# Gate and up of fourteen of sixteen experts: rows stationary and weights moving, half of the contraction in three f32r passes

## The chip, the cores and the metric

The kernel runs on one core of a Trainium2 chip. Of the core's engines five matter here: TensorE (matrix products, PE in the rows; PEld is its weight load), VectorE (DVE), ScalarE (ACT), GpSimd (POOL) and SyncE (SP), which here mostly issues DMA transfers. Each engine works through its own queue in order; engines meet by semaphores. The metric is the device time of one launch in microseconds, lower is better.

## The reference

One step of a one-layer streaming encoder on 576 tokens (512 of a new stream, 64 of a running one), with D = 1024. After a mixer (trailing-window pooling beside differential attention) comes the part that is changed, a hierarchical mixture of 16 experts of inner width 256. Each token picks one of four groups and two experts in it.

```
x = x + concat([pool_out, attn_out]) @ w_out
h2 = rmsnorm(x, g_ffn)
...                                   # routing: combine[t, e], two experts per token
for e in range(N_EXPERTS):
    he = jax.nn.silu(h2 @ w_gate[e]) * (h2 @ w_up[e])
    moe = moe + combine[..., e:e + 1] * (he @ w_down[e])
x = x + moe
y = rmsnorm(x, g_final)
```

All inputs and outputs are f32. Weights of gate, up and down are 1 MB each per expert.

## The kernel before, in words

The first 246 of 434 us do the mixer, the output projection and the routing. Then comes a loop over the experts; a pass is what the engines do for one expert, and up to 128 tokens (CAP) go to each. An overflow path for further tokens is not taken with these inputs.

**Data.** GpSimd gathers the tokens' rows of h2 by index from DRAM (`gather_h2`, L702), three experts ahead. TensorE transposes them (`transpose_rows`, L1191) into PSUM, ScalarE evicts them in eight pieces with the gain g_ffn into `xT` (`rows_out`, L1592). The weights lie in a ring of four slots; SyncE loads gate and up of expert i+4 (L477, L481) when gate and up of expert i are done (`up_full`), and down of expert i+3 (L485) when down of expert i-1 is done. One semaphore per slot, `ring_loaded`, counts 16 for each of the three loads, so 48 mean that all of an expert's weights are there. The slots lie in buffers that the rows call ring, region_a (two slots) and region_w: experts 3, 7, 11 and 15 are in region_w.

**Gate and up** (`gate_up`, L1197 to L1203). The weights are stationary: 32 products of a 128x128 block with 128 rows moving, in f32, for which the profile shows two records each, 64 in all. The result has the inner width on the partitions.

**Down** (`down_split`, L1212 to L1224) works in f32r: each operand x is split into hi, its f32r rounding, and lo, the rounded remainder x - hi, and three passes give hi·hi + hi·lo + lo·hi. ScalarE makes the weights' hi (`wd_his`, L1606), VectorE their lo (`wd_los`, L2158), in place in the ring slot. In a pass TensorE does gate and up of expert i, the transposes of expert i+1, the token lists of a later expert, and down of expert i-1.

**ScalarE** per pass: the square sum of a row set that is complete (from expert 6 on, L1619), `silu` (L1613), eight `rows_out`, `wd_his` of the next expert.

**VectorE** per pass: the product of silu and up with its hi and lo (L2151 to L2153), the token lists (L2144, L2145), the one-hot matrix of a later expert (L2035), from expert 6 on the final normalisation of finished rows (a reciprocal root in small steps, L2174 to L2179, and L2184), the weighted add of down's result to the gathered accumulator (`add_rows`, L2168), and `wd_los` of the next expert.

**GpSimd** per pass issues the indirect transfers: gather of h2, stores of finished rows (from expert 6 on), store and gather of the accumulator (L702, L707).

The order on every engine is that of the program text. The three lines that carry the waits named below:

```
sp.wait_ge(up_full, i + 1); load_gate_up(i % RING, expert_at(i + RING))       # SyncE, pass i
pe.wait_ge(ring_loaded[u], it * 48 + 48)                                      # TensorE, ahead of gate and up
act.wait_ge(ring_loaded[i % RING], 48 * (i // RING + 1))                      # ScalarE, ahead of wd_his
```

## Time and profile before

| | us |
|---|---|
| median of 3 runs | 437.52 (434.93 to 439.68) |
| profiled execution | 435.72 |
| its span | 433.6 |
| TensorE busy in the span | 413.9 (95%) |
| VectorE busy | 273.2 (63%) |
| ScalarE busy | 197.8 (46%) |
| GpSimd busy | 126.3 (29%) |

The rows come from the profiled execution, whose span is counted from its first to its last instruction; the 2.1 us beside it lie around the span. Busy time of an engine does not count branches, semaphores and the issue of transfers. What matters for a single pass is which wait ends last in it, not the average over the span.

### The profile page before, as it was taken

What the parts mean: (1) busy time and instruction counts of PE and PEld (TensorE: products, weight loads), DVE (VectorE), ACT (ScalarE), POOL (GpSimd) and SP (SyncE); (2) the same over time, 40 slices, a digit from 0 to 9 for tenths busy, and PEclk for the clock granted to TensorE, in tenths of its full rate; (3) what the DMA queues carried; (4) which work ended last, traced back from release to release, by engine and by line L of the source; (5) the groups of instructions that cost most, each with busy time, mean ns of one, the idle gap of its engine ahead of it and who ended that gap; (6) DMA issues with size and microseconds to landing.
All of it is one profiled execution on the core that took longest, in us unless ns stands there. A gap on an engine that the chain in (4) does not pass through costs nothing.

```text
span 433.6 us, 7776 instructions
## 1 busy us (share of the span) xinstructions
PE 413.9 (95%) x2919; PEld 364.1 (84%) x2919; DVE 273.2 (63%) x655; ACT 197.8 (46%) x485; POOL 126.3 (29%) x209
## 2 busy tenths in 40 slices
PE   6899999999999999999999999999989999999991
PEld 3687999997876886788887799999989999999981
DVE  2756430805759898635346898755566777776974
ACT  5566230705565766332222734444544555555632
POOL 2012000200034325151000323333334555554443
PEclk9999999999999999999999999999999999999997
DMA  7951704406000049923223789899999989986121
GB/s 250 323 182 50 231 2 135 169 2 202 2 1 3 0 155 418 373 97 147 97 98 129 245 322 421 335 403 379 355 339 341 374 332 386 364 321 251 59 89 47
DMA packets 32073, 91.36 MB, mean 211 GB/s; under 512 B 11200, under 2 KB 11712, under 8 KB 27942
## 3 DMA queue, kind: packets, MB, share of 16 engines
q1 hardware_dynamic: 20790, 71.97, 44.4%
q0 software_dynamic: 11248, 18.93, 12.3%
q8 instruction: 21, 0.34, 0.4%
q14 instruction: 14, 0.11, 0.1%
HBM read 86.38 MB, written 26.01 MB: 259 GB/s over the span
## 4 chain that ended last, share of the span: by engine, by line
PE 78%; DMA 7%; DVE 6%; ACT 4%; issue 3%; POOL 0%; SPq 0%; DVEq 0%; ACTq 0%; POOLq 0%
PE ps L1201 23%; PE ps L829 10%; PE ps L831 9%; PE ps L830 9%; DMA region_w<-in_w_down 5%; PE ps L1218 3%; PE ps L1219 3%; PE ps L1223 3%; PE ps L1194 3%; PE ps L993 2%; PE ps L1135 2%; PE ps L958 2%; DMA region_x<-in_x_prompt 1%; PE ps L976 1%; PE ps L1122 1%
## 5 line engine op out<-in xcount | busy, mean ns | idle before, releaser
L1201 PEld LDWEIGHTS ps<-region_p,region_a 128*128 128x128 f32 x512 | 58.3, 192 | 1.0 <-DVE region_p L2042 0.4
L1201 PE MATMUL ps<-region_p,region_a 128*128 128x128 f32 x512 | 58.5, 275 | 0.0
L831 PE MATMUL ps<-region_a_r,region_w_r 128*128 128x288 f32 x192 | 56.5, 295 | 0.0
L829 PE MATMUL ps<-region_a_r,ring_r 128*128 128x288 f32 x128 | 40.6, 317 | 0.0
L830 PE MATMUL ps<-region_a_r,ring_r 128*128 128x288 f32 x128 | 37.7, 295 | 0.0
L831 PEld LDWEIGHTS ps<-region_a_r,region_w_r 128*128 128x128 f32 x192 | 36.0, 188 | 0.0
L1592 ACT ACTIVATE region_p<-ps,gffn_sb 128x128 f32<-128x128 f32 x116 | 31.6, 384 | 7.7 <-PE ps L1194 7.7
L1613 ACT ACTIVATE region_t<-ps 128x256 f32<-128x256 f32 x16 | 6.1, 384 | 57.8 <-PE ps L1201 57.8
L1201 PEld LDWEIGHTS ps<-region_p,region_w 128*128 128x128 f32 x256 | 29.1, 192 | 1.8 <-issue 1.6
L702 POOL DMA_INDIRECT region_x<-h_rows,lists x13 | 16.7, 1283 | 47.3 <-DVE slot_w L2145 47.3
L1201 PE MATMUL ps<-region_p,region_w 128*128 128x128 f32 x256 | 29.3, 275 | 1.2 <-DMA region_w<-in_w_down 1.2
L829 PEld LDWEIGHTS ps<-region_a_r,ring_r 128*128 128x128 f32 x128 | 24.1, 188 | 6.8 <-issue 3.3
L1201 PEld LDWEIGHTS ps<-region_p,ring 128*128 128x128 f32 x256 | 29.1, 192 | 0.8 <-DVE region_p L2064 0.5
L1201 PE MATMUL ps<-region_p,ring 128*128 128x128 f32 x256 | 29.3, 276 | 0.4 <-DVE region_p L2064 0.4
L2151 DVE TENSOR_TENSOR region_t_r<-region_t,ps 128x256 fp32r<-128x256 f32 x16 | 6.7, 418 | 33.7 <-ACT region_t L1613 33.7
L2168 DVE SCALAR_TENSOR_TENSOR mix<-ps,slot_w,mix 128x1024 f32<-128x1024 f32 x15 | 19.2, 1281 | 10.6 <-PE ps L1223 6.3
L1783 DVE TENSOR_SCALAR region_q<-ps 128x288 f32<-128x288 f32 x8 | 3.7, 457 | 34.0 <-PE ps L831 34.0
L830 PE MATMUL ps<-region_w_r,mix_r 128*128 128x512 f32 x64 | 25.0, 391 | 0.0
L1218 PE MATMUL ps<-region_q_r,region_t_r 128*128 128x512 f32 x60 | 24.7, 411 | 0.0
L830 PEld LDWEIGHTS ps<-region_a_r,ring_r 128*128 128x128 f32 x128 | 24.1, 188 | 0.0
L1453 ACT ACTIVATE region_p<-ps,negm 128x128 f32<-128x128 f32 (+4 forms) x40 | 20.8, 528 | 5.8 <-DVE negm L1815 5.8
L707 POOL DMA_INDIRECT out_y_prompt<-region_x,lists x12 | 12.0, 1004 | 34.1 <-DVE region_x L2184 31.0
(365 smaller groups left out, 1020.1 us busy)
## 6 DMA issues: line engine op xcount, KB each, us to landing
region_a<-in_w_gate SPq DMA_DIRECT2D x8, 1024.0 KB, 9.3
region_a<-in_w_up SPq DMA_DIRECT2D x8, 1024.0 KB, 17.5
region_a<-in_w_down SPq DMA_DIRECT2D x8, 1024.0 KB, 18.5
region_w<-in_w_in SPq DMA_DIRECT2D x2, 2048.0 KB, 10.1
region_w<-in_w_out SPq DMA_DIRECT2D x2, 2048.0 KB, 7.9
ring<-in_w_gate SPq DMA_DIRECT2D x4, 1024.0 KB, 8.6
ring<-in_w_up SPq DMA_DIRECT2D x4, 1024.0 KB, 17.2
ring<-in_w_down SPq DMA_DIRECT2D x4, 1024.0 KB, 13.2
```

Of the source, the lines that this page charges most:

```text
L702: pool.indirect_dma_start(out=dst, out_offset=None, in_=src, in_offset=bass.IndirectOffsetOnAxis(ap=at, axis=0), bounds_check=bound[n], oo ...
L829: pe.matmul(out, lhs_hi, rhs_hi, start=first, stop=False)
L830: pe.matmul(out, lhs_hi, rhs_lo, start=False, stop=False)
L831: return pe.matmul(out, lhs_lo, rhs_hi, start=False, stop=last)
L1194: ins = pe.transpose(ps[:, k // 4, (k % 4) * P:(k % 4 + 1) * P], src[:, k, :], ident[:, :])
L1201: ins = pe.matmul(ps[:, 2 + b, (first + c) * P:(first + c + 1) * P], w[:, k, c * P:(c + 1) * P], xT[:, b, k, :], start=(k == 0), stop=(k = ...
L1218: pe.matmul(ps[:, bank + half, :], he_hi[:, b, c, :], w_hi[:, c, n], start=(c == 0), stop=False)
L1219: pe.matmul(ps[:, bank + half, :], he_hi[:, b, c, :], wd_lo[u][:, c, n], start=False, stop=False)
L1223: ins = pe.matmul(ps[:, bank + half, :], he_lo[:, b, c, :], w_hi[:, c, n], start=False, stop=(c == FC - 1))
L1453: ins = act.activation(prob[0:m, n % 2, c, 0:w], ps[0:m, 2 * (n % 2) + c, 0:w], ACT.Exp, bias=negm[0:m, n % 2, c:c + 1], scale=-1.0, accum ...
L1592: return act.activation(xT[:, b, k, :], ps[:, k // 4, (k % 4) * P:(k % 4 + 1) * P], ACT.Copy, scale=gffn_sb[:, k:k + 1])
L2168: dve.scalar_tensor_tensor(acc, ps[:, bank:bank + 2, :], slot_w[:, w:w + 1], acc, ALU.mult, ALU.add).then_inc(added, 1)
```

## The change

For experts 1 to 14, gate and up are computed the other way round: the rows `xT` are stationary and the weights move, 256 columns at a time, so the result has the tokens on the partitions. Of the eight chunks of the contraction (128 each), chunks 4 to 7 stay f32 products, and chunks 0 to 3 (NF = 4) are done as three f32r passes. That needs:

- hi and lo of the rows' first four chunks: hi by ScalarE's eviction itself, lo by VectorE from PSUM (`rows_lo`, four operations);
- hi and lo of the first half of the gate and up weights: hi by two copies of ScalarE (`gu_his`, two passes ahead), lo of gate and half of up by VectorE (`gu_los`), the other half of up by GpSimd (`gu_lo_part`, POOL_FROM = 512);
- the product of silu and up transposed for down: two transposes between the halves of the down product before it (`transpose_he`), hi by ScalarE, lo by VectorE (`he_hi_out`, `he_lo_out`), in place of two of VectorE's three operations on that product.

GpSimd also takes one of the two lo halves of the down weights of experts 1 to 13 (`wd_lo_half`). The load of g_final moves from SyncE's pass 2 to its pass 4, the counting of overflowing tokens from VectorE's passes 0 and 1 to 2 and 3, and some semaphores are merged. Experts 0 and 15 keep the old form. The diff, cut to its core (semaphore names and the waits that merely got a new name are left out):

```diff
+NF = 4
+POOL_FROM = 512
...
+ring_r = [ring0_r[:, :], region_a_r[:, 0:6144], region_a_r[:, 6144:12288], region_w_r[:, 0:6144]]
+wgu_sb = [r[:, 0:2 * WB].rearrange("p (a k f) -> p a k f", a=2, k=KC) for r in ring]
+wgu_part = [[r[:, a * WB:a * WB + NF * FE] for a in range(2)] for r in ring]
+wgu_lo = [[r[:, a * WB:a * WB + NF * FE] for a in range(2)] for r in ring_r]
+wgu_hi = [[region_v_r[:, 0:NF * FE], region_v_r[:, 2304:2304 + NF * FE]],
+          [region_w_r[:, 6144:6144 + NF * FE], region_w_r[:, 7168:7168 + NF * FE]]]
+xT_hi = region_p_r[:, :].rearrange("p (b k s) -> p b k s", b=2, k=KC)
...
+xT_lo = w_hi_extra[:, :].rearrange("p (b k s) -> p b k s", b=2, k=4)
...
-        if i == 2:
+        if i == 4:
             sp.wait_ge(routed, 1)
-            sp.dma_start(gfin, g_final.rearrange("(a d) -> a d", a=1).to_broadcast([P, D])).then_inc(gfin_loaded, 16)
+            sp.dma_start(gfin, g_final.rearrange("(a d) -> a d", a=1).to_broadcast([P, D])).then_inc(gains_loaded, 16)
...
+    def wd_lo_half(i):
+        pool.wait_ge(wd_hi_ready, FC * i + 2)
+        pool.tensor_tensor(wd_lo[i % RING][:, 1, :], wd_sb[i % RING][:, 1, :], wd_hi(i)[:, 1, :].bitcast(F32),
+                           ALU.subtract).then_inc(lo_by_pool, 1)
...
+    def gu_lo_part(i):
+        r = slice(POOL_FROM, NF * FE)
+        pool.wait_ge(gu_hi_ready, 2 * i)
+        pool.tensor_tensor(wgu_lo[i % RING][1][:, r], wgu_part[i % RING][1][:, r], wgu_hi[i % 2][1][:, r].bitcast(F32),
+                           ALU.subtract).then_inc(lo_by_pool, 1)
...
+        if 1 <= i + 1 <= E - 3:
+            wd_lo_half(i + 1)
+        if POOL_FROM < NF * FE and 3 <= i + 2 < E - 1:
+            gu_lo_part(i + 2)
...
+    def gate_up_mixed(slot, b, i, signal):
+        hi, lo = wgu_hi[slot % 2], wgu_lo[slot]
+        for a in range(2):
+            out = ps[:, 2 + b, a * FE:(a + 1) * FE]
+            for k in range(NF, KC):
+                pe.matmul(out, xT[:, b, k, :], wgu_sb[slot][:, a, k], start=(k == NF), stop=False)
+            if a == 0:
+                pe.wait_ge(xlo_ready, i)
+                pe.wait_ge(gu_lo_ready, i)
+            elif POOL_FROM < NF * FE and not (isinstance(i, int) and i < 3):
+                pe.wait_ge(lo_by_pool, 2 * i - 3)
+            for k in range(NF):
+                f = slice(k * FE, (k + 1) * FE)
+                ins = three_passes(out, xT_hi[:, b, k, :], xT_lo[:, b, k, :], hi[a][:, f], lo[a][:, f], False, k == NF - 1)
+        ins.then_inc(signal, 1)
+    def transpose_he(u, i):
+        pe.wait_ge(he_ready, i + 1)
+        for c in range(FC):
+            ins = pe.transpose(ps[:, 6 + u % 2, FE + c * P:FE + (c + 1) * P], he_tok[:, u % 2, c * P:(c + 1) * P], ident[:, :])
+        ins.then_inc(heT_full, 1)
+    def down_split(u, i, bank, between=None):
...
+            if half == 0 and between is not None:
+                between()
...
+        if first or left == 0:
+            gate_up(u, b, up_full)
+        else:
+            gate_up_mixed(u, b, i, up_full)
...
+            down_split((u - 1) % RING, i - 1, 4, lambda: transpose_he(u, i))
...
+    def gu_his(i):
+        act.wait_ge(ring_loaded[i % RING], 48 * (i // RING + 1))
+        if i >= 2:
+            act.wait_ge(up_full, i - 1)
+        for a in range(2):
+            act.copy(wgu_hi[i % 2][a], wgu_part[i % RING][a]).then_inc(gu_hi_ready, 1)
+    def mixed(i):
+        return 1 <= i < E - 1
+    def rows_hi(i):
+        b = i % 2
+        for k in range(NF, 4):
+            rows_out(b, k)
+        for k in range(NF):
+            ins = act.activation(xT_hi[:, b, k, :], ps[:, 0, k * P:(k + 1) * P], ACT.Copy, scale=gffn_sb[:, k:k + 1])
+        ins.then_inc(xhi_ready, 1)
+    def he_hi_out(i):
+        act.wait_ge(heT_full, i)
+        act.copy(he_hi[:, i % 2], ps[:, 6 + i % 2, FE:2 * FE].rearrange("p (c s) -> p c s", c=FC)).then_inc(heT_hi, 1)
...
         silu(i)
         if i + 1 < E:
             act.wait_ge(xg_transposed, i + 2)
-            for k in range(4 if i == 0 else 0, KC):
-                ins = rows_out((i + 1) % 2, k)
-            ins.then_inc(xT_act, 1)
+            if mixed(i + 1):
+                rows_hi(i + 1)
+            if i >= 1:
+                for k in range(4 if mixed(i + 1) else 0, KC):
+                    ins = rows_out((i + 1) % 2, k)
+                ins.then_inc(xT_act, 1)
+            if mixed(i):
+                he_hi_out(i)
             if i < E - 2:
                 wd_his(i + 1)
             if i == E - 3:
                 wd_his(E - 1)
+            if mixed(i + 2):
+                gu_his(i + 2)
...
+        if mixed(i):
+            dve.tensor_tensor(gact[:, b], gact[:, b], up, ALU.mult).then_inc(he_ready, 1)
+            return
...
+    def he_lo_out(i):
+        dve.wait_ge(heT_hi, i)
+        dve.tensor_tensor(he_lo[:, i % 2], ps[:, 6 + i % 2, FE:2 * FE].rearrange("p (c s) -> p c s", c=FC),
+                          he_hi[:, i % 2].bitcast(F32), ALU.subtract).then_inc(he_lo_ready, 1)
+    def rows_lo(i):
+        b = i % 2
+        dve.wait_ge(xhi_ready, i)
+        for k in range(NF):
+            ins = dve.scalar_tensor_tensor(xT_lo[:, b, k, :], ps[:, 0, k * P:(k + 1) * P], gffn_sb[:, k:k + 1],
+                                           xT_hi[:, b, k, :].bitcast(F32), ALU.mult, ALU.subtract)
+        ins.then_inc(xlo_ready, 1)
+    def gu_los(i):
+        n = NF * FE
+        for a in range(2):
+            dve.wait_ge(gu_hi_ready, 2 * (i - 1) + a + 1)
+            m = POOL_FROM if a == 1 and i >= 3 else n
+            ins = dve.tensor_tensor(wgu_lo[i % RING][a][:, 0:m], wgu_part[i % RING][a][:, 0:m],
+                                    wgu_hi[i % 2][a][:, 0:m].bitcast(F32), ALU.subtract)
+        ins.then_inc(gu_lo_ready, 1)
+    def by_pool(i):
+        return 1 <= i <= E - 3
     def wd_los(i):
-        for c in range(FC):
+        for c in range(1 if by_pool(i) else FC):
...
             rows_out(1).then_inc(xT_dve, 1)
+            rows_lo(1)
         he_out(i)
         if i == 0:
+            gu_los(1)
...
+        if i >= 1 and mixed(i + 1):
+            rows_lo(i + 1)
+        if mixed(i):
+            he_lo_out(i)
...
+        if mixed(i + 2):
+            gu_los(i + 2)
+        if i == 2:
             incl = count_overflow()
-        if i == 1:
+        if i == 3:
             place_overflow(incl)
```

The order of ScalarE's work, from the hi copies of expert 6's down weights to those of expert 7 (region_q_r holds hi of down, region_p the rows, region_t the result of silu). Before:

```order
L1606 CAST region_q_r<-region_a 128x1024 x2
L1619 ACTIVATE region_q,ssq<-mix 128x1024
L1613 ACTIVATE region_t<-ps 128x256
L1592 ACTIVATE region_p<-ps,gffn_sb 128x128 x8
L1606 CAST region_q_r<-region_w 128x1024 x2
```

And now:

```order
L1675 CAST region_q_r<-region_a 128x1024 x2
L1683 CAST region_w_r<-region_w 128x1024 x2
L1713 ACTIVATE region_q,ssq<-mix 128x1024
L1707 ACTIVATE region_t<-ps 128x256
L1694 ACTIVATE region_p_r<-ps,gffn_sb 128x128 x4
L1661 ACTIVATE region_p<-ps,gffn_sb 128x128 x4
L1699 CAST region_t_r<-ps 128x256
L1675 CAST region_q_r<-region_w 128x1024 x2
```

The second row is new: hi of expert 7's gate and up (its slot is region_w), which needs `ring_loaded` of that slot at 48, stands ahead of the square sum, of silu of expert 6 and of the rows of expert 7. The copy of 128x256 is hi of the activations.

VectorE from the add of pass 6 to the one-hot of pass 7 (mix holds the accumulators, w_hi_extra lo of the rows). Before:

```order
L2168 SCALAR_TENSOR_TENSOR mix<-ps,slot_w,mix 128x1024
L2158 TENSOR_TENSOR region_w_r<-region_w,region_q_r 128x1024 x2
L2151 TENSOR_TENSOR region_t_r<-region_t,ps 128x256
L2152 TENSOR_TENSOR region_t<-region_t,ps 128x256
L2153 TENSOR_TENSOR region_t_r<-region_t,region_t_r 128x256
L2144 TENSOR_SCALAR lists<-ps 128x4
L2145 TENSOR_REDUCE slot_w<-ps 128x1
L2035 TENSOR_TENSOR region_v<-iota_one,rm 128x640
```

And now:

```order
L2301 SCALAR_TENSOR_TENSOR mix<-ps,slot_w,mix 128x1024
L2291 TENSOR_TENSOR region_w_r<-region_w,region_q_r 128x1024
L2281 TENSOR_TENSOR ring_r<-ring,region_v_r 128x1024
L2281 TENSOR_TENSOR ring_r<-ring,region_v_r 128x512
L2253 TENSOR_TENSOR region_t<-region_t,ps 128x256
L2245 TENSOR_SCALAR lists<-ps 128x4
L2246 TENSOR_REDUCE slot_w<-ps 128x1
L2272 SCALAR_TENSOR_TENSOR w_hi_extra<-ps,gffn_sb,region_p_r 128x128 x4
L2264 TENSOR_TENSOR region_t_r<-ps,region_t_r 128x256
L2136 TENSOR_TENSOR region_v<-iota_one,rm 128x640
```

One half of the down remainder is gone, the gate and up remainders of expert 8 (in ring) stand in its place, the product is one operation, and four remainders of rows and one of the activations are new.

GpSimd from one gather of h2 to the gather of the accumulator in a pass from 6 on (summed_rows is the accumulator in DRAM). Before:

```order
L702 DMA region_x<-h_rows,lists 128x1024
L707 DMA out_y_prompt<-region_x,lists 512x1024
L707 DMA out_y_sample<-region_x,lists 64x1024
L707 DMA summed_rows<-mix,lists 576x1024
L702 DMA mix<-summed_rows,lists 128x1024
```

And now:

```order
L713 DMA region_x<-h_rows,lists 128x1024
L718 DMA out_y_prompt<-region_x,lists 512x1024
L718 DMA out_y_sample<-region_x,lists 64x1024
L718 DMA summed_rows<-mix,lists 576x1024
L713 DMA mix<-summed_rows,lists 128x1024
L762 TENSOR_TENSOR region_w_r<-region_w,region_q_r 128x1024
L769 TENSOR_TENSOR ring_r<-ring,region_v_r 128x512
```

The two subtractions stand at the end of the pass, ahead of the next pass's gather; the second waits for ScalarE's copies of an expert two passes on.

## Rows read from the trace of the kernel before

**Rows 1.** Windows: stretch, length; busy PE, PEld, DVE, ACT, POOL; clock, DMA share, GB/s.
```profile
288.90:299.90 11.00, 11.00 (x91) 10.50 (x90) 5.66 (x9) 4.55 (x11) 4.10 (x3) 1.00 0.97 387
365.90:376.90 11.00, 11.00 (x91) 10.49 (x90) 8.29 (x20) 5.73 (x14) 5.99 (x6) 1.00 0.94 364
```
**Rows 2.** Timeline of TensorE: start, length, what, [idle before]; experts 7 and 14.
```profile
323.20 7.38 PE L1201 MATMUL ps<-region_p,region_w 128*128 128x128 f32 x64 [1.21 <-DMA region_w<-in_w_down]
...
400.02 7.31 PE L1201 MATMUL ps<-region_p,region_a 128*128 128x128 f32 x64
```
**Rows 3.** Chain of waits in 334 to 343: start, length on the chain, what.
```profile
334.41 7.14 PE ps L1201 x64
341.55 0.87 PE ps L1194 x8
```
**Rows 4.** Timeline of TensorE ahead of the loop: f32 and f32r, 288 columns.
```profile
174.76 1.13 PE L1029 MATMUL ps<-mix,region_x 128*128 128x288 f32 x4
175.73 0.60 PE L1001 MATMUL ps<-ident,region_t 128*128 128x128 f32 x4
...
154.01 0.29 PE L829 MATMUL ps<-region_a_r,ring_r 128*128 128x288 f32 x1
154.14 0.29 PE L830 MATMUL ps<-region_a_r,ring_r 128*128 128x288 f32 x1
```
**Rows 5.** SyncE's timeline, then transfers in 298:310 and 380:395 (KB each, us to landing).
```profile
300.06 0.38 SPq L485 DMA_DIRECT2D region_w<-in_w_down  x1
383.76 0.38 SPq L485 DMA_DIRECT2D region_a<-in_w_down  x1
...
region_w<-in_w_down SPq DMA_DIRECT2D x1, 1024.0 KB, 23.0
region_x<-h_rows,lists POOLq DMA_INDIRECT x2, 9.5
...
region_a<-in_w_down SPq DMA_DIRECT2D x1, 1024.0 KB, 11.1
```
**Rows 6.** Timeline of ScalarE from silu of expert 6 on.
```profile
318.19 0.38 ACT L1613 ACTIVATE region_t<-ps 128x256 f32<-128x256 f32 x1 [4.05 <-PE ps L1201]
319.07 2.18 ACT L1592 ACTIVATE region_p<-ps,gffn_sb 128x128 f32<-128x128 f32 x8 [0.49 <-PE ps L1194]
323.09 1.99 ACT L1606 CAST region_q_r<-region_w 128x1024 fp32r<-128x1024 f32 x2 [1.84 <-DMA region_w<-in_w_down]
324.99 1.05 ACT L1619 ACTIVATE region_q<-mix 128x1024 f32<-128x1024 f32 x1
```
**Rows 7.** Timeline of VectorE in pass 6; then groups by shape (busy, mean ns).
```profile
319.74 0.22 DVE L2144 TENSOR_SCALAR lists<-ps 128x4 int32<-128x4 f32 x1
...
319.95 0.82 DVE L2035 TENSOR_TENSOR region_v<-iota_one,rm 128x640 bf16<-128x640 f32 x1
320.68 0.15 DVE L2174 TENSOR_SCALAR root<-ssq 128x1 f32<-128x1 f32 x1
...
322.46 1.28 DVE L2184 SCALAR_TENSOR_TENSOR region_x<-mix,root,region_k 128x1024 f32<-128x1024 f32 x1
323.66 1.28 DVE L2168 SCALAR_TENSOR_TENSOR mix<-ps,slot_w,mix 128x1024 f32<-128x1024 f32 x1
324.86 2.35 DVE L2158 TENSOR_TENSOR region_w_r<-region_w,region_q_r 128x1024 fp32r<-128x1024 f32 x2
...
L2151 DVE TENSOR_TENSOR region_t_r<-region_t,ps 128x256 fp32r<-128x256 f32 x16 | 6.7, 418 | 33.7 <-ACT region_t L1613 33.7
L1827 DVE SCALAR_TENSOR_TENSOR region_p<-region_p,coef 128x128 f32<-128x128 f32 x4 | 1.4, 352 | 0.1
```
**Rows 8.** GpSimd's timeline, then a VectorE line: ns min/median/max, first and last start.
```profile
38.28 0.61 POOL L629 CAST w_hi_extra<-region_a_r 128x512 fp32r<-128x512 f32 x1 [1.11 <-DVE region_a_r L1716]
38.84 1.07 POOL L630 CAST w_hi_extra<-region_a_r 128x512 fp32r<-128x512 f32 x1
...
L1733 DVE SCALAR_TENSOR_TENSOR region_w_r<-region_w,gmix_sb,ring_r x16: 739/742/1095, 33.0 to 84.8; 128x512 fp32r<-128x512 f32 x16
```

More of the change, by code:

```diff
@@ L404, in build @@
         he_lo_ready = sem("he_lo_ready")
+        heT_full = sem("heT_full")
+        heT_hi = sem("heT_hi")
+        gu_hi_ready = sem("gu_hi_ready")
+        gu_lo_ready = sem("gu_lo_ready")
+        lo_by_pool = sem("lo_by_pool")
+        xhi_ready = sem("xhi_ready")
+        xlo_ready = sem("xlo_ready")
         wd_hi_ready = sem("wd_hi_ready")
@@ L946, in _ @@
             pe.wait_ge(ktok_evac, NT)
-            pe.wait_ge(hist_evac, 1)
+            pe.wait_ge(ktok_evac, NT + 1)
             def scores(n):
@@ L1259, in lists_of @@
                     pe.wait_ge(idx_ready, i + n + EARLY + (1 if first and n == 0 else 0))
+                    if n == EARLY and not (isinstance(it, int) and i <= 1):
+                        pe.wait_ge(he_lo_ready, i)
                     slot_lists((u + n) % RING * EPG + it + (u + n) // RING, (u + n) % RING)
@@ L1263, in expert @@
                     pe.wait_ge(xT_dve, i + 1)
-                pe.wait_ge(xT_act, i + 1)
+                pe.wait_ge(xT_act, i + 1 if first else i)
                 pe.wait_ge(ring_loaded[u], it * 48 + 48)
-                gate_up(u, b, up_full)
+                if isinstance(it, int) and i == 1:
+                    pe.wait_ge(xhi_ready, 1)
+                if first or left == 0:
+                    gate_up(u, b, up_full)
+                else:
+                    gate_up_mixed(u, b, i, up_full)
                 if isinstance(it, int) and i == 1:
@@ L1281, in expert @@
                         pe.wait_ge(state_evac, 1)
-                    pe.wait_ge(he_ready, i)
-                    if not (isinstance(it, int) and i == 1):
+                    if isinstance(it, int) and i == 1:
+                        pe.wait_ge(he_ready, 1)
+                    else:
+                        pe.wait_ge(heT_hi, i - 1)
                         pe.wait_ge(added, i - 1)
                     pe.wait_ge(wd_lo_ready, i)
-                    down_split((u - 1) % RING, i - 1, 4)
+                    if not isinstance(it, int) or 2 <= i <= E - 2:
+                        if POOL_FROM == NF * FE or (isinstance(it, int) and i == 2):
+                            pe.wait_ge(lo_by_pool, i - 1)
+                        else:
+                            pe.wait_ge(lo_by_pool, 2 * i - 4)
+                    down_split((u - 1) % RING, i - 1, 4, lambda: transpose_he(u, i))
                 if left == 1:
                     pe.wait_ge(idx_ready, E + EARLY + 1)
-                    pe.wait_ge(he_ready, i + 1)
+                    pe.wait_ge(heT_hi, i)
+                    pe.wait_ge(he_lo_ready, i + 1)
                     pe.wait_ge(wd_lo_ready, i + 1)
@@ L1773, in _ @@
             step(dve.tensor_tensor(lam_in[:, 0:2, :], lam_in[:, 0:2, :], lam_in[:, 2:4, :], ALU.mult))
-            dve.tensor_reduce(lam_t[:, 0:2], lam_in[:, 0:2, :], X, ALU.add).then_inc(lam_dots, 1)
+            dve.tensor_reduce(lam_t[:, 0:2], lam_in[:, 0:2, :], X, ALU.add).then_inc(lam_by_dve, 1)
             dve.wait_ge(consts_made, 2)
             step(dve.reciprocal(inv_cnt[:, :], inv_cnt[:, :]))
-            dve.wait_ge(gsub_loaded, 16)
+            dve.wait_ge(gains_loaded, 16)
             step(dve.tensor_scalar(gsub[:, :], gsub[:, :], 1.0 - LAMBDA_INIT, None, ALU.mult))
@@ L2238, in _ @@
             dve.wait_ge(squared, E - RING)
-            dve.tensor_scalar(last_m[:, 1:2], last_ss[:, 0:1], 1.0 / D, EPS, ALU.mult, ALU.add).then_inc(last_bias, 1)
+            dve.tensor_scalar(last_m[:, 1:2], last_ss[:, 0:1], 1.0 / D, EPS, ALU.mult, ALU.add).then_inc(last_root, 1)
             dve.wait_ge(down_done, 2 * E)
```

67 lines of the change are left out of this document (31 added, 36 removed).

## The prediction

> **What bounds the kernel now.** I read the busy time by stretch first. One expert takes 11.00 us, and TensorE is busy for all 11.00 of them, in the fifth pass shown as in the twelfth, at granted clock 1.00, which is the upper of its two levels, 2.4 GHz; VectorE has 5.66 busy in the early pass and 8.29 in the late one, ScalarE 4.55 and 5.73 [rows 1]. The reader is to see that TensorE sets the pace, and in the last columns that the DMA engines are busy 0.97 and 0.94 beside it. So two limits lie close together. The timeline of TensorE says how close: gate and up of expert 7 start at 323.20 only after 1.21 us idle, released by the weights of that expert [rows 2]. Those weights were issued at 300.06 and took 23.0 us to land, so 323.06; those of expert 14 were issued at 383.76 and took 11.1, so 394.9 [rows 5]. Between the two lie seven experts: (394.9 - 323.06) / 7 = 10.26 us from landing to landing. Weights land in the order of issue, and a backlog of 23 us means that an earlier issue does not bring an earlier landing. From the pass of expert 7 (S7 = 323.20) to that of expert 14 (S14 = 400.02) go 76.8 us, 10.97 each [rows 2]. TensorE thus gains on a weight stream that is just 0.7 us per expert faster than it, and at expert 7 the margin is zero.
>
> I sum to S14, the last pass whose start the change can move, and add what pass 14 itself saves. The sum is made against the profiled execution, 435.72 us, which is 1.8 under the median of the three runs, 437.52; I add the 1.8 at the end.
>
> **The change on TensorE.** Removed: 64 records of gate and up, 7.14 us [rows 3]. Added: 16 f32 products of 256 columns and 24 f32r passes of 256 columns. An f32 product of 288 columns advances by (175.73 - 174.76) / 4 = 0.2425 us, so 256 columns are about 0.216; an f32r pass of 288 columns advances by 0.13 [rows 4], so 256 columns are 0.118, and at most 0.13 if the pass has a floor. 16 x 0.216 + 24 x 0.118 = 6.29 (6.57 with the floor). Two more transposes, at 0.87 / 8 = 0.109 each [rows 3], give 0.22. Net 7.14 - 6.29 - 0.22 = 0.63 us saved per expert (0.35 with the floor), so a TensorE pass is 10.37 instead of 11.00, and 14 passes are 8.8 us. That is all that the change can win.
>
> **The change on ScalarE.** It adds two copies of 128x1024 per expert, and one of 128x256; the eight row evictions stay eight. Busy time is no matter (5.73 + 2.0 + 0.4 of some 10.4). The order is. The copies for expert i+2 stand at the end of iteration i and wait until all three of its weights have landed. Behind them in the same queue stand the square sum, silu of expert i+1 and the row evictions for expert i+2, without which TensorE can start neither down nor the next gate and up. Before, these had all been done when the weights landed, and TensorE began 0.14 us after. Now from landing to start there is a chain: two copies 1.99, square sum 1.05, silu 0.38, eight evictions 2.18 [rows 6], together 5.60. So Sj cannot lie before landing + 5.6. For expert 7: the load of g_final (1024 f32 spread to 128 partitions, 512 KB, at the 387 GB/s of [rows 1] 1.35 us) is moved from ahead of its weights to behind them, so 323.06 - 1.35 + 5.60 = 327.3, **4.1 us later than before**. TensorE gets there early anyway (6 passes save 3.8 us at most), so this is a wait, and the gain of the first passes is lost in it. For expert 14 the same bound gives 394.9 + 5.6 = 400.5, against 400.02 before.
>
> **The change on VectorE.** From expert 6 on its pass is: product 0.42, lists 0.21, four remainders of rows 4 x 0.35 = 1.41, remainder of the activations 0.42, one-hot 0.73, reciprocal root 1.78, finish 1.20, add 1.20, half of the down remainder 1.17, gate remainder 1.17, and half of up's 0.59 [rows 7]: 10.30 us, where it was 8.29. (0.73, 1.78, 1.20 and 1.20 are distances between starts.) That lies beside TensorE's 10.37 by 0.07. It is no cover at all: whatever VectorE loses to anyone else becomes the period. If it loses nothing, seven passes from 327.3 at 10.37 give 399.9, which the landing bound raises to 400.5.
>
> **The change on GpSimd.** It adds a subtraction of 128x1024 and one of 128x512. No row shows such a thing. The nearest is its cast of 512 elements, 0.61, which reads one operand [rows 8]; with two operands 1.22 per 512 at most, so 1536 elements cost between 1.8 and 3.7 us a pass. Its busy time was 5.99 of 11, so it holds, and what it delays is the gather of rows for expert i+4 behind a wait for the weights of expert i+2: after the landing come copies of 2.0, at most 3.7 on GpSimd and 9.5 for the gather to land [rows 5, 6], 15.2 in all, while the transposes that need it come a whole pass and the gate and up of pass i+3 later, 5.6 + 10.4 + 6.3 = 22.3; I cost it at nothing. If that cover were gone, TensorE's transposes would wait. But the two engines disturb each other: where the cast at 38.84 ran beside a VectorE operation with two operands, it took 1.07 for 0.61, and the longest such operation of VectorE took 1.095 where the median is 0.742 [rows 8]. So one meeting of two 512-wide operations costs VectorE 0.35. GpSimd and VectorE are released by the same ScalarE copies here, so they do meet; I take two meetings a pass, 0.70, between nothing and the full 3.7.
>
> The Trainium skill ("SBUF — State Buffer", section "Who interferes with whom") says that a VectorE instruction with two SBUF inputs contends with a GpSimd instruction that reads SBUF, and that the later one stands still for the whole of the other. The trace agrees that both are lengthened [rows 8]; no row shows a full stop. By that rule the loss would be nearer the long end, which is rival (c), 449 to 462 against the 441 of the sum.
>
> The Trainium skill ("GPSIMD Engine Reference", section "Elementwise — side-by-side cycle accounting") has an f32 subtraction's kin of 2048 elements at 4497 ns on GpSimd; by it, an estimate, 1536 elements are 3.4 us.
>
> **The sum.** VectorE's pass is 10.30 + 0.70 = 11.0. S14 = 327.3 + 7 x 11.0 = 404.3, 4.3 later than before. Pass 14 is 0.6 shorter, expert 15 is untouched: +3.7, 439.4 for a profiled execution, **441.2 us** on the median's scale. Nothing else is moved: the counting of overflow (two iterations later) falls in passes where VectorE has no finish; and at the start VectorE has two remainders and four of rows, 2 x 1.17 + 1.41 = 3.75, ahead of the second pass, of which 8 f32 products (1.73) cover a part, so 2.0 late, which disappears in the wait for expert 7.
>
> **Rivals.**
> (a) VectorE keeps up, the weights alone decide. S14 = 400.5, +0.5, less 0.6: 435.6, on the median's scale **437.4**. For it: the price of a meeting is shown by one pair of rows only. Against: 0.07 us of room.
> (b) TensorE gains all it can. This needs the weights 5 us earlier at expert 7. 435.72 - 8.8 + 2.0 for the second expert's start = 428.9, so **430.7**. For it: gate and up of expert i+4 are issued when expert i's are done, and that comes earlier; the wait in question showed once in sixteen passes; and my chain of 5.6 assumes that the weights land as late as before. Against: DMA share 0.97 and a backlog of 23 us.
> (c) GpSimd and VectorE exclude each other. If half of GpSimd's 3.7 us falls on VectorE, its pass is 10.30 + 1.83 = 12.13; S14 = 327.3 + 84.9 = 412.2, +12.2 - 0.6: 447.3, so **449.1**, slower than before. All of it: 13.96 a pass, 460 at the end and 462 on that scale. The point from which it decides is a VectorE pass of 11.0. For it: [rows 8], and that the subtractions of both engines are released by the same copies. Against: GpSimd's subtractions could fall where VectorE works out of PSUM (the add, the rows, the product).
> (d) The passes of 256 columns are no cheaper than those of 288: 0.28 us less saved per expert. TensorE's pass is then 10.65, still under VectorE's 11.0, so no time of its own; it is inside the forecast.
>
> **Chances and range.** A measurement here tells about 1% from no change, so "same" is 433.1 to 441.9. My forecast, 437 to 445: 0.30, half of it under 441.9. (a), including small shifts either way: 0.19, all within 1%. (b): 0.24, since the weights need land only some microseconds earlier. (c): 0.27. That is faster 0.24, same 0.34, slower 0.42. The range from 430 to 454 takes in (b) at its low end and (c) with up to two thirds of GpSimd's time on VectorE; left out is the rest of (c) and little under (b). The forecast's own range is 437 to 445.
>
> **What would show it.** Right: in the chain of waits, gate and up of expert 7 start near 327 after some 5 us idle, released by ScalarE's row evictions, themselves behind a copy that waited for the weights; gate and up of an expert are busy 6.3 us; the starts of the passes 8 to 14 lie about 11 apart, with VectorE at 10 or more of each; GpSimd's two subtractions take 2 to 4 us a pass, and VectorE's remainders last longer than 1.17. Wrong: a start of expert 7 before 323 (then (b)); starts 10.4 apart with VectorE not waited for (then (a)); VectorE's remainders at twice their length and starts 12 apart (then (c)); gate and up at 7 us or more, which would be a price of the 256-column passes that none of my rows shows.

## The result and the profile after

The changed kernel takes 463.3 us (median of 4 runs, 462.25 to 463.99), the kernel before 437.14: slower, ratio 1.0615, 95% interval 1.0577 to 1.0654. The profiled execution has a span of 461.6 against 433.6, so 28.0 us are to be accounted for. From the start of one expert's gate and up to the start of the next, a table of both:

| passes | before | after | difference |
|---|---|---|---|
| start of pass 0, and pass 0 | 246.03, 9.56 | 246.81, 9.61 | +0.8 |
| 1 | 11.32 | 15.21 | +3.9 |
| 2 | 10.98 | 10.40 | -0.6 |
| 3, 4 | 11.01, 10.97 | 16.73, 13.63 | +8.4 |
| 5 to 7 | 34.38 | 31.18 | -3.2 |
| 8 | 10.98 | 12.92 | +1.9 |
| 9 to 12 | 43.92 | 54.27 | +10.4 |
| 13 | 10.87 | 12.33 | +1.5 |
| 14 | 13.47 | 18.33 | +4.9 |

Three stretches, as in [rows 1]: pass 5 and pass 7 are what TensorE could do, pass 9 is typical of the loss.

```profile
312.39:322.79 10.40, 10.40 (x69) 9.41 (x68) 7.11 (x14) 6.71 (x14) 7.64 (x5) 1.00 0.95 348
333.18:343.57 10.39, 10.39 (x68) 9.41 (x67) 9.58 (x24) 7.86 (x16) 5.58 (x5) 1.00 0.97 364
356.49:370.06 13.57, 10.76 (x68) 9.39 (x67) 13.29 (x24) 7.74 (x16) 10.10 (x8) 1.00 0.89 323
```

In pass 9 VectorE is busy 13.29 of 13.57 us and TensorE 10.76: the pace has gone over to VectorE. But its work has not grown from pass 7 (9.58 busy) to pass 9 by 3.7 us; one operation has. The timeline of VectorE, by its own loop, which hands TensorE's next pass its operands: the one-hot of its pass 6 (as in [rows 7]), an operation of the overflow counting in its passes 2 and 3, the one-hots of its passes 7 and 8, and a step of the root in pass 13:

```profile
332.98 0.81 DVE L2136 TENSOR_TENSOR region_v<-iota_one,rm 128x640 bf16<-128x640 f32 x1
...
287.65 4.06 DVE L2204 TENSOR_SCALAR region_k<-region_k 128x16 f32<-128x16 f32 x1
...
303.78 4.15 DVE L2226 TENSOR_TENSOR region_k<-region_k 128x80 f32<-128x80 f32 x1
...
343.38 4.01 DVE L2136 TENSOR_TENSOR region_v<-iota_one,rm 128x640 bf16<-128x640 f32 x1
...
356.24 4.72 DVE L2136 TENSOR_TENSOR region_v<-iota_one,rm 128x640 bf16<-128x640 f32 x1
...
423.08 3.82 DVE L2311 SCALAR_TENSOR_TENSOR root<-root 128x1 f32<-128x1 f32 x1
```

And GpSimd's two subtractions in VectorE's passes 6, 7 and 8:

```profile
328.17 2.39 POOL L762 TENSOR_TENSOR region_a_r<-region_a,region_q_r 128x1024 fp32r<-128x1024 f32 x1
330.50 1.30 POOL L769 TENSOR_TENSOR region_w_r<-region_w,region_w_r 128x512 fp32r<-128x512 f32 x1
...
343.06 2.39 POOL L762 TENSOR_TENSOR region_w_r<-region_w,region_q_r 128x1024 fp32r<-128x1024 f32 x1
345.39 1.30 POOL L769 TENSOR_TENSOR ring_r<-ring,region_v_r 128x512 fp32r<-128x512 f32 x1
...
356.64 2.40 POOL L762 TENSOR_TENSOR ring_r<-ring,region_q_r 128x1024 fp32r<-128x1024 f32 x1
358.97 1.30 POOL L769 TENSOR_TENSOR region_a_r<-region_a,region_w_r 128x512 fp32r<-128x512 f32 x1
```

The one-hot takes 0.81 where the pair has ended (331.8) and 4.01 or 4.72 where it meets it: 343.38 + 4.01 = 347.39, that is 0.7, its own work, after the pair's end at 346.69. An operation on 128x16 elements takes 4.06, one step of the root on 128x1 3.82. GpSimd's own lengths do not change (2.39 and 1.30). So a VectorE operation waits for the whole pair and then does its work. What ends late next is the product of silu and up, for which TensorE's transposes wait nine times, 19.5 us in all. That is shown by the table of waits, in which TensorE never waits for GpSimd inside the loop, and by the chain of waits, where VectorE's rows (the add, the remainders and the product; the first two are shown) stand ahead of the next gate, whose 8 f32 records take 1.73:

```profile
PE ps L1261 <- DVE region_t L2253: 19.5, 9, 4.8
```
```profile
350.28 1.28 DVE mix L2301
351.56 1.13 DVE ring_r L2291
...
356.65 1.73 PE ps L1246 x8
```

In two of the passes the clock adds to the loss. In pass 1 TensorE waits 2.59 us for VectorE's remainder of expert 1's gate and up weights, and in 262 to 265, while it is busy throughout, its granted clock is 0.50, the lower of its two levels (1.2 GHz). In pass 14 it waits 3.21 us for the product, which comes late behind the held-up step of the root, and in 437 to 441.4 its granted clock is 0.74.

### The profile page after: what moved, and what is told of

It reads as the page before. It is cut to its first block, busy times and chain, and to the rows that moved or that the text cites. A ratio compares the mean times of both kernels' runs of the same rounds, so it can differ in the third digit from the quotient of the medians.

```text
span 461.6 us, 7342 instructions
## 1 busy us (share of the span) xinstructions
PE 415.5 (90%) x2610; PEld 353.1 (76%) x2611; DVE 326.9 (71%) x712; ACT 227.5 (49%) x527; POOL 176.0 (38%) x234
## 4 chain that ended last, share of the span: by engine, by line
PE 64%; DVE 20%; issue 5%; ACT 5%; DMA 5%; POOL 0%; SPq 0%; DVEq 0%; ACTq 0%; POOLq 0%
PE ps L857 11%; PE ps L859 10%; PE ps L858 10%; PE ps L1246 7%; PE ps L1229 3%; DVE region_a_r L2281 2%; PE ps L1021 2%; DMA ring<-in_w_down 2%; DVE root L2311 2%; PE ps L1270 2%; PE ps L1271 2%; PE ps L1163 2%; PE ps L1275 2%; DMA region_x<-h_rows,lists 2%; DVE mix L2301 2%
## 5 line engine op out<-in xcount | busy, mean ns | idle before, releaser
L1246 PE MATMUL ps<-region_a,region_p 128*128 128x256 f32 x128 | 31.5, 390 | 0.0
L2136 DVE TENSOR_TENSOR region_v<-iota_one,rm 128x640 bf16<-128x640 f32 x15 | 31.1, 2079 | 0.0
L1713 ACT ACTIVATE region_q<-mix 128x1024 f32<-128x1024 f32 x11 | 11.7, 1060 | 37.1 <-DVE mix L2301 37.1
L1246 PEld LDWEIGHTS ps<-region_a,region_p 128*128 128x128 f32 x128 | 24.6, 197 | 3.9 <-DVE region_p L2143 0.5
L1261 PE MATMUL ps<-ident,region_t 128*128 128x128 f32 x28 | 6.0, 297 | 19.5 <-DVE region_t L2253 19.5
L718 POOL DMA_INDIRECT summed_rows<-mix,lists x12 | 18.0, 1503 | 13.5 <-DVE mix L2301 11.3
L1617 ACT ACTIVATE region_v<-region_q 128x512 f32<-128x512 f32 (+1 forms) x10 | 6.3, 627 | 32.0 <-DVE region_q L2023 21.8
L1261 PEld LDWEIGHTS ps<-ident,region_t 128*128 128x128 f32 x28 | 3.2, 140 | 24.0 <-DVE region_t L2253 23.3
L857 PE MATMUL ps<-region_w_r,region_p_r 128*128 128x256 f32 x56 | 18.5, 330 | 2.6 <-DVE region_a_r L2281 2.6
L2023 DVE TENSOR_TENSOR region_q<-ps,region_q 128x512 f32<-128x512 f32 (+1 forms) x10 | 6.8, 688 | 18.8 <-PE ps L859 18.2
## 6 DMA issues: line engine op xcount, KB each, us to landing
region_w<-in_w_in SPq DMA_DIRECT2D x2, 2048.0 KB, 10.4
```

What stands on the lines that cost most here:

```text
L718: pool.indirect_dma_start(out=dst, out_offset=bass.IndirectOffsetOnAxis(ap=at, axis=0), in_=src, in_offset=None, bounds_check=bound[n], oo ...
L857: pe.matmul(out, lhs_hi, rhs_hi, start=first, stop=False)
L1246: pe.matmul(out, xT[:, b, k, :], wgu_sb[slot][:, a, k], start=(k == NF), stop=False)
L1713: act.activation(squares, xacc[:, i % RING, :], ACT.Square, accum_out=ssq[:, i % 2:i % 2 + 1]).then_inc(squared, 1)
L2136: dve.tensor_tensor(onehot_all[:, i % RING], iota_1, wide(col, [P, NT, P]), ALU.is_equal).then_inc(onehot_ready, 1)
```

## The experiments

The theory after the comparison: a VectorE operation of some kinds stands still while GpSimd subtracts (A). The rivals: VectorE's added work alone sets the pace (B); TensorE waits for GpSimd's results (C). Ratios are to the kernel before, run on the same chip.

**GpSimd does not subtract (e1_no_subtract).**
```diff
-pool.tensor_tensor(wd_lo..., ALU.subtract).then_inc(lo_by_pool, 1)
+pool.sem_inc(lo_by_pool, 1)          # the same for gu_lo_part; TensorE reads hi in those places
```
Expected: 

> GpSimd's two subtractions are left out (it only signals; TensorE reads the hi part in their place, in as many passes as before). Theory A (exclusion: a VectorE operation with two SBUF operands that begins while GpSimd subtracts stands still until GpSimd's pair of subtractions ends, 3.2 to 3.9 us a pass): the one-hot is back at 0.8 us, passes 8 to 13 go from 13.6 to 10.4 to 10.6, passes 3 and 4 lose about 4 us each, the last pass 3 to 4; the whole is near 437 (432 to 442), and the wait for the weights of expert 7 shows up. Theory B (VectorE's own added work sets the period, and the stretched operations only fill time that it would wait anyway): passes 8 to 13 stay above 13 and the whole stays within 2 us of 463. Theory C (TensorE waits for GpSimd's results): as A in time, but with the one-hot still long.


Measured: 442.41, ratio 1.012 (1.006 to 1.018), just above the range of 432 to 442. The one-hot is back, its group in the table of lines:
```profile
L2134 DVE TENSOR_TENSOR region_v<-iota_one,rm 128x640 bf16<-128x640 f32 x15 | 12.2, 817 | 0.0
```
Passes 9 to 11 are 10.40, 10.39, 10.39. That is A, 21 us of the 26; B would have left 463, and C the one-hot long. And the wait that I had forecast for expert 7 appears, in ScalarE's timeline first, then TensorE's:
```profile
321.36 2.00 ACT L1681 CAST region_w_r<-region_w 128x1024 fp32r<-128x1024 f32 x2 [4.06 <-DMA region_w<-in_w_down]
```
```profile
326.85 1.93 PE L1244 MATMUL ps<-region_w,region_p 128*128 128x256 f32 x8
```
The weights landed at 321.3 (forecast 321.7), and gate and up of expert 7 began 5.5 us later (forecast 5.6), at 326.85 (forecast 327.3). TensorE's idle time there was 1.19 us and not some 5, since its passes 1 to 3 had run late.

**VectorE does it all (e2_all_on_vector).**
```diff
-POOL_FROM = 512
+POOL_FROM = 1024     # and both halves of the down remainder on VectorE, wd_lo_half dropped
```
Expected: 

> GpSimd's share goes back to VectorE: it makes both halves of the down remainder and all of up's, 1.76 us more work per pass, none on GpSimd. Theory A: no operation is stretched, VectorE's pass is 10.3 + 1.76 = 12.06, so passes 6 to 13 are about 12.1 each, passes 3 and 4 lose some 3 us each: the whole near 451 (446 to 455), faster than with GpSimd's help although VectorE does more. Theory B: more work on the engine that sets the period, 8 passes x 1.76 slower: about 477.


Measured: 441.77, ratio 1.012 (1.007 to 1.018), below the range of 446 to 455. More work on VectorE, 21.5 us less time: GpSimd's help cost more than the work it took. Passes 9 to 11 are 11.35, not 12.06, by this window:
```profile
361.08:372.43 11.35, 10.61 (x69) 9.33 (x68) 11.07 (x25) 7.97 (x16) 6.59 (x6) 1.00 0.98 379
```
So VectorE's pass in the change, without hold-ups, is 11.35 - 1.76 = 9.6 and not my 10.30.

**Memsets in place of the subtractions (e3_memset).**
```diff
-pool.tensor_tensor(wd_lo..., ALU.subtract).then_inc(lo_by_pool, 1)
+pool.memset(wd_lo[i % RING][:, 1, :].bitcast(F32), 0.0).then_inc(lo_by_pool, 1)   # gu_lo_part too
```
Expected: 

> GpSimd's two subtractions are replaced by two memsets into the same places (work left out: the remainders it wrote are zeros), so it writes SBUF and reads none. If only GpSimd's reads shut VectorE out, VectorE's operations keep their lengths beside the memsets (one-hot 0.8) and the time is that of the run without subtractions, about 437. If any access of GpSimd does, the operation beside them ends when the memsets end, some 1 to 2 us later than without, and passes 8 to 13 are 11 to 12: about 445 to 450. Theory B: 463.


Measured: 440.76, ratio 1.012 (1.010 to 1.015). A memset of GpSimd and the one-hot run side by side at full length:
```profile
358.50 0.97 POOL L762 MEMSET region_a_r<- 128x1024 f32 x1
```
```profile
358.85 0.82 DVE L2134 TENSOR_TENSOR region_v<-iota_one,rm 128x640 bf16<-128x640 f32 x1
```
Had the two memsets (the second, of 128x512, starts at 359.39 and takes 0.54) held the one-hot up as the subtractions do, it would have gone on until 0.7 after their end, and lasted some 1.8 us. So GpSimd's writes hold nothing up, and what the memsets leave out, the reads, must be what does.

**Another place in GpSimd's queue (e4_order).**
```diff
-                if i > RING + 1:            # ahead of store_acc
-                    pool.wait_ge(final_ready, i - 1 - RING)
-                    store_out(i - 2, out_stored[i % 2])
...
                     gu_lo_part(i + 2)
+                if i > RING + 1: ...        # the same three lines, behind
```
Expected: 

> Same work, another place in GpSimd's queue: from expert 6 on it issues the stores of finished rows behind the two subtractions instead of ahead of them, so that the pair begins some 2 us earlier, while VectorE works out of PSUM. Theory A: the one-hot is held up for 0.5 to 1.5 us instead of 3.3, passes 8 to 13 are 11 to 12 instead of 13.6: about 451 (445 to 456). Theory B and C: no change, 463.


Measured: 454.52, ratio 1.044 (1.040 to 1.047): A, with passes of 12.28 and a hold-up of 2.6 instead of 3.2 to 3.9; both are longer than I expected (11 to 12, and 0.5 to 1.5). VectorE, then GpSimd:
```profile
365.48 1.12 DVE L2272 SCALAR_TENSOR_TENSOR w_hi_extra<-ps,gffn_sb,region_p_r 128x128 fp32r<-128x128 f32 x4
366.51 0.41 DVE L2264 TENSOR_TENSOR region_t_r<-ps,region_t_r 128x256 fp32r<-128x256 f32 x1
366.84 3.42 DVE L2136 TENSOR_TENSOR region_v<-iota_one,rm 128x640 bf16<-128x640 f32 x1
```
```profile
365.94 2.40 POOL L762 TENSOR_TENSOR region_a_r<-region_a,region_q_r 128x1024 fp32r<-128x1024 f32 x1
368.27 1.30 POOL L769 TENSOR_TENSOR region_a_r<-region_a,region_v_r 128x512 fp32r<-128x512 f32 x1
```
The first two, which take one operand from PSUM, keep their lengths beside the subtraction; the one-hot, with both operands in SBUF, waits for the end of the pair.

**One-hot with one tensor operand (e7_onehot_one_operand).**
```diff
-dve.tensor_tensor(onehot_all[:, i % RING], iota_1, wide(col, [P, NT, P]), ALU.is_equal)
+for t in range(NT):
+    ins = dve.tensor_scalar(onehot_all[:, i % RING, t, :], iota_one[:, :], rm[:, t, e:e + 1], None, ALU.is_equal)
```
Expected: 

> The one-hot is made by five operations with one tensor operand and a scalar per row instead of one with two tensor operands, all else as in the changed kernel. If any two-operand operation stands still, the hold-up moves to the next ones, the root's (3 us or more on one of them), and the time stays within 3 us of 463. If it was the one-hot's own form (broadcast operands, bf16 result) that suffers, nothing is stretched and the time is near 445. If operations with one operand stand still as well, one of the five does.


Measured: 463.52, ratio 1.064 (1.057 to 1.071). VectorE's timeline, the five of its pass 8 and the first of its pass 9:
```profile
356.91 4.91 DVE L2137 TENSOR_SCALAR region_v<-iota_one,rm 128x128 bf16<-128x128 f32 x5
...
370.68 4.12 DVE L2137 TENSOR_SCALAR region_v<-iota_one,rm 128x128 bf16<-128x128 f32 x1
```
The first of the five takes 4.12. So one SBUF operand is enough for this form; my "two operands" was too narrow.

**One part alone (e8_half_alone).** The kernel before with `wd_lo_half` on GpSimd:
```diff
+                if 1 <= i + 1 <= E - 3:
+                    wd_lo_half(i + 1)
...
-                for c in range(FC):                                   # VectorE, wd_los
+                for c in range(1 if 1 <= i <= E - 3 else FC):
```
Expected: 

> One part of the change alone: the kernel before, with the second half of the down remainder of experts 1 to 13 made by GpSimd instead of VectorE. Exclusion: some VectorE operation of each pass lasts up to 2.4 us longer, VectorE has 8.3 - 1.2 + 2.4 = 9.5 of 11.0 us, so TensorE hides it: 436, within 1% of before, with the stretched operations in the trace. If the hold-up falls on what TensorE waits for (the product of silu and up), 1 to 2 us a pass: 446 or more.


Measured: 435.76, ratio 1.000 (0.998 to 1.003). VectorE, then GpSimd, in pass 8:
```profile
342.18 2.12 DVE L2164 TENSOR_TENSOR region_t_r<-region_t,region_t_r 128x256 fp32r<-128x256 f32 x1
```
```profile
341.60 2.41 POOL L752 TENSOR_TENSOR ring_r<-ring,region_q_r 128x1024 fp32r<-128x1024 f32 x1
```
The operation of 0.42 takes 2.12, and TensorE, at 10.98 a pass, does not notice. Such a hold-up, which costs 3 us a pass in the change, costs nothing where VectorE has room: hold-ups included it is busy 9.72 of 11.00 us in 356.2 to 367.2.

**The down weights apart (e5_down_apart).** As the first experiment, with
```diff
-                signal = signal or ring_loaded[slot]        # load_down
+                signal = signal or down_loaded[slot]
-                act.wait_ge(ring_loaded[i % RING], 48 * (i // RING + 1))      # gu_his
+                act.wait_ge(ring_loaded[i % RING], 32 * (i // RING + 1))
...
```
TensorE's wait ahead of gate and up goes to 32 in the same way, and the copies of the down weights wait for the new semaphore.
Expected: 

> As e1_no_subtract (GpSimd's subtractions left out), and the down weights signal a semaphore of their own, so that the copies of gate and up, and gate and up themselves, no longer wait for the down weights of the same expert. If those late copies were what e1 lost in its passes 6, 7, 8 and 12 (11.8, 13.6, 11.6 and 12.4 instead of 10.4, together 7.9 us), these passes come back to 10.4 and the time is about 434.5 (432 to 437). If the weight stream as a whole is late, gate and up too, nothing changes: 442.


Measured: 439.79, ratio 1.008 (1.005 to 1.011), above the range of 432 to 437. Passes 4 to 10 are 10.37 to 10.40 as expected, so the late copies are confirmed. But passes 11 and 12 are 14.11 and 16.18, which I had not expected; TensorE, then VectorE, in pass 11:
```profile
373.35 1.56 PE L1221 MATMUL ps<-ident,region_x 128*128 128x128 f32 x8 [1.94 <-DMA region_x<-h_rows,lists]
```
```profile
370.78 1.28 DVE L2300 SCALAR_TENSOR_TENSOR mix<-ps,slot_w,mix 128x1024 f32<-128x1024 f32 x1 [2.23 <-DMA mix<-summed_rows,lists]
```
Both wait for a gather, and in pass 12 TensorE waits 2.84 us for one. Behind these waits its granted clock is 0.72 in 375 to 379.05 and 0.59 in 390 to 395.23, where it is busy throughout: an estimate from these figures, 4.05 x 0.28 + 5.23 x 0.41, makes the clock 3.3 of the 8.3 us that the two passes take beyond those of the kernel before. Transfers begun in 285 to 300, and in 360 to 375 (us to landing):
```profile
mix<-summed_rows,lists POOLq DMA_INDIRECT x2, 10.0
...
mix<-summed_rows,lists POOLq DMA_INDIRECT x2, 22.0
region_x<-h_rows,lists POOLq DMA_INDIRECT x1, 23.6
```
The gather of the accumulator lands after 10.0 us early and after 22.0 late (before: 10.7 and 18.9 in these stretches).

**Fewer stores (e10_fewer_stores).** As the last, with
```diff
-rows_to(yp_rows, N_PROMPT, ...)
+rows_to(yp_rows, N_PROMPT if i >= E - 2 else 1, ...)      # the sample rows too
```
Expected: 

> As e5_down_apart, with the indirect stores of finished rows cut to one row each (experts 0 to 13; work left out), some 0.3 MB less to move per pass of about 4. If transfers are what took back the gain in e5's passes 11 and 12 (14.1 and 16.2 us; TensorE waits for the gathered rows, VectorE for the gathered accumulator, both 21 us from issue to landing), these come back to 10.4 to 11.5 and the time is 431 (429 to 434), below the kernel before. If the order in GpSimd's queue holds the gathers up, and not the transfers, nothing changes: 440.


Measured: 437.1, ratio 1.001 (0.999 to 1.003): passes 11 and 12 at 11.78 and 14.85, the accumulator's gather at 17.9 in 360 to 375. The direction is that of the transfers, the size a third of what I expected; how the rest divides between bytes, order in the queue and the clock stays open.

**The counting of overflow early again (e6_order_count_early)**, on the kernel of e4_order:
```diff
-                if i == 2:
+                if i == 0:
                     incl = count_overflow()
-                if i == 3:
+                if i == 1:
```
Expected: 

> As e4_order, with the counting of overflowing tokens back in VectorE's passes 0 and 1, where GpSimd has no or one subtraction. If passes 3 and 4 (16.7 and 13.6) are long because small VectorE operations of that counting stood still beside GpSimd's pair, they come back to 10.4 each, 9.5 less, and pass 1 grows by up to 4: 445 to 449. If they are long for another reason (the clock, the weights), no change: 454.5.


Measured: 454.62, ratio 1.042 (1.037 to 1.047): missed. Passes 3 and 4 do come back to 10.40 and 10.38 (30.29 in e4, -9.5), but passes 1 and 2 grow to 16.31 and 15.47 (+6.1, an operation of the counting again takes 4.46 beside GpSimd), and pass 6 to 12.59, since ScalarE now waits for the weights. The cost moves along, it does not go.

**Pass 1.** Its wait of 2.6 us was tried in three steps. First (e9_first_remainder_later), wd_los(0) behind gu_los(1):
```diff
-            wd_los(0)                 # ahead of VectorE's loop
+                if i == 0:
+                    wd_los(0)         # in the loop, ahead of wd_los(1)
```
Expected: 

> The changed kernel with one thing moved on VectorE: the remainder of expert 0's down weights (2.4 us) comes behind the first gate and up remainders instead of ahead of them. If pass 1 (15.2 us, 11.3 before) is long because TensorE waits 2.6 us for those remainders and then works on at a lower granted clock, it falls to 11.3 to 12.5 and the whole to 459.5 to 460.5, since nothing behind it waits for the weights. If the loss of pass 1 has another cause (the rows' gather, the lists), pass 1 stays at 15 and the whole at 463.


Measured: 463.63, ratio 1.063 (1.059 to 1.067): no. Pass 1 is 14.75, the wait is there as before:
```profile
258.86 0.36 PE L857 MATMUL ps<-region_w_r,region_p_r 128*128 128x256 f32 x1 [2.58 <-DVE region_a_r L2281]
```
VectorE had been idle at that place. Second (e11_repaired), the change repaired: all remainders on VectorE, the down weights apart, and wd_los(0) later. Expected: 

> The change with three repairs, all arithmetic kept: GpSimd's share on VectorE (as e2), the down weights on a semaphore of their own (as e5), the first remainder later (as e9). VectorE's pass was 11.35 in e2 from expert 6 on, against 10.98 of a pass before: pass 1 at 11.5, passes 2 to 5 at 10.4 to 12, 6 to 13 at 11.4, the last at 13.5: expert 15 starts 3 us later than before, 437 to 440, no different from before within 1%. If VectorE's load is no limit, passes of 10.4 throughout: 431.


Measured: 440.64, ratio 1.010 (1.007 to 1.012), just above the 437 to 440 expected; passes 8 to 12 are at 11.34 to 11.35 as expected, but pass 1 is at 15.91 where 11.5 was. Third (e12_first_weights_early), on top of that:
```diff
                 if i == 0:
+                    gu_los(1)
                     dve.wait_ge(xg_transposed, 2)
...
                 if i == 0:
-                    gu_los(1)
                     lists_out(0)
```
Expected: 

> As e11_repaired, and the lo of expert 1's gate and up weights (2.35 us on VectorE) made ahead of that expert's rows, where VectorE stood idle for 1.98 us, instead of behind the rows and the first product. If TensorE's wait of 2.59 in pass 1 is for this remainder and its place behind rows, row remainders and product, the wait goes (0 to 0.5 left), pass 1 falls from 15.9 to 13 to 14 (VectorE has two us less to catch up) and the whole to 437.5 to 439. If the rows' remainders end last there anyway, pass 1 stays above 15 and the time at 440.6.


Measured: 440.25, ratio 1.011 (1.009 to 1.012). The wait of 2.59 is gone and pass 1 is 13.70, as expected; what is late next there are VectorE's lists:
```profile
266.53 0.27 PE L1215 MATMUL ps<-region_q,region_v 128*128 128x8 bf16 x5 [2.69 <-DVE slot_w L2240]
```
The whole, expected at 437.5 to 439, gains 0.4, less than these runs can tell: pass 12 took 0.7 back (12.05 for 11.35).

## Why the prediction was wrong, step by step

**TensorE's saving: right.** 8 records of 1.73 and 12 passes of 0.12 make a gate of 3.17, both 6.33, against 6.29 forecast; a pass is 10.39 (10.37). (The forecast's 0.118 per f32r pass does not follow from its row, since 0.13 x 256 / 288 is 0.116; measured are 0.12, so the slip costs nothing.)

**ScalarE's chain at expert 7: right in mechanism, not reached in the change**, which was 10 us late by then for another reason (it started at 333.18). Without GpSimd's work it stands at 326.85 against 327.3, and with the down weights on their own semaphore it goes.

**VectorE's pass: mis-sized, 9.6 for 10.30.** Some was counted twice where operations overlap: the four row remainders take 1.13 end to end for 1.41. By itself this would have made the change faster than forecast.

**The step that failed: the price of a meeting of GpSimd and VectorE.** I took 0.35 per meeting from one pair of short operations [rows 8], twice a pass, 0.70. It is 3.2 to 3.9 a pass, a full stop for as long as GpSimd's pair of subtractions lasts. That was rival (c), which I gave 0.27 and priced at 449.1 with half of GpSimd's time on VectorE and at 462 with all of it. It was all of it: 13.57 a pass, against 13.96 for the full stop. The rule of the Trainium skill ("SBUF — State Buffer", section "Who interferes with whom") had said so, and the trace agrees: writes alone do not hold up (the memsets), operations with one SBUF operand and one in PSUM are not held up, a form with a single SBUF tensor (`tensor_scalar`, which that section lists as able to take the shared port) is. I set a rule that named the whole instruction below a pair of rows in which the GpSimd operation was itself only 0.6 long, so that no longer stop could have shown. Longer ones did stand in the trace of the kernel before, with the engines the other way round; GpSimd, then VectorE:
```profile
130.31 1.16 POOL L655 TENSOR_TENSOR osc<-osc 128x4 f32<-128x4 f32 x1
```
```profile
130.18 1.23 DVE L1739 TENSOR_TENSOR region_w_r<-region_w,ring_r 128x1024 fp32r<-128x1024 f32 x1
```
GpSimd's operation takes 0.20 where it meets nothing; here it ends at 131.47, just after VectorE's at 131.41. So the prediction's "no row shows a full stop" holds of the rows that were picked, not of the trace.

That the whole, 463.3, comes so near to the 462 of (c) is in part luck. There expert 7 starts at 327.3 and seven passes take 13.96 each, 97.7 us; in the change it started at 333.18, made late by passes 1, 3 and 4, and the seven passes took 89.9. GpSimd's own work came out at the upper end of its bounds (1.8 to 3.7 us), 2.39 + 1.30.

The place of the meeting was wrong too. I took the two engines' subtractions to meet, since the same ScalarE copies release both. VectorE's remainders never met GpSimd's pair and keep their lengths (1.22 for the one at 337.89, 1.82 for the two from 339.02): GpSimd comes to its pair later, behind its transfers, and meets the one-hot and the root.

Worse, the meeting is no accident that happens at some place: VectorE finishes a row, GpSimd stores it and the accumulator and then subtracts, which falls on VectorE's next one-hot, whose delay makes the next finish late. GpSimd's timeline shows the first step, the store that waits for the finish (L2317); three more transfers are issued behind it, and at 356.64 the subtraction begins:
```profile
350.64 1.01 POOL L718 DMA_INDIRECT out_y_prompt<-region_x,lists  x1 [2.37 <-DVE region_x L2317]
```
From TensorE's pass 8 to its pass 13 every pass repeats it.

**The counting of overflow: costed at nothing, +8.4.** I named its cover (no finish in those passes) but not that one of its small operations could be stopped; one was in each of VectorE's passes 2 and 3, by 3.7 and 3.9 (4.06 and 4.15 for the 0.35 and 0.24 of e5). Without the stop TensorE's pass 3 is 11.11 and pass 4 10.37 (e5), so the cover was good for all but the 0.7 by which pass 3 exceeds 10.4. **Pass 1: 2.0 forecast, 3.9 measured**, the clock included. **Pass 14: 0.6 saved by forecast, 4.9 lost**, to the held-up step of the root and the clock behind it. **The gathers: costed at nothing** from a landing time of 9.5, read in 298 to 310 [rows 5]. In 360 to 375 of the same trace the accumulator's gather took 18.9, and in e5 22.0. In the change itself they were not late there (9.1).

**How much could be had.** e5 has no hold-up and no late copies and still takes 1.008 of before. Its passes 4 to 10 take 72.7 us against 78.3, its passes 11 and 12 30.3 against 22.0, when the gathers are late: the gain is given back. No run came near rival (b). In number e5 is near to (a), 439.8 for 437.4, but not in mechanism: it has no late copies, and loses at the gathers and in pass 1 instead. With all arithmetic kept, the best versions were e11 and e12, which these runs cannot tell apart, 1% behind the kernel before: there VectorE sets passes of 11.34.

## What to carry to other kernels

Work moved from VectorE to GpSimd must be priced with VectorE standing still for as long as GpSimd reads SBUF, and placed where VectorE works out of PSUM or waits anyway. Where VectorE had 9.6 of TensorE's 10.4 us to work, the help cost more than it took over; where it had 7.1 of 11.0 (e8: 8.29 less the 1.17 handed over), it cost nothing. When an operation's price comes from a row, check that the row was long enough to show the effect, and look through the trace for a longer one. And where two limits lie 7% apart (TensorE 10.98, weights 10.26), a gain on the first can be worth at most the distance to the second; no run here got as far as the second.

## What the runs showed of the hardware that was not expected

In the loop VectorE was held up every time one of its operations in SBUF met GpSimd's pair, and GpSimd never: in the change's 15 one-hots the mean is 2.08 us for 0.81, while the subtractions of 128x1024 took 2.39 and those of 128x512 1.29 to 1.30 on average in every group, met or not. But this is not so everywhere. Ahead of the loop GpSimd is the one that waits, in the pair of rows at 130 above, and at the two casts of [rows 8] the engines took turns: VectorE's operations at 38.36 and 39.36 took 1.08 and 1.09 for 0.74, and the cast between them 1.07 for 0.61. What decides which engine waits is not shown. In the change VectorE did not get in between GpSimd's two subtractions (343.38 to 347.39 spans both). VectorE operations shown as beginning up to 0.4 us ahead of GpSimd's row (287.65 against 288.05, 356.24 against 356.64) were stopped all the same, so by the starts in the rows it was not always "the later one", as the prediction put the rule, that stood still.
